# A decoder block on eight cores: the last own tiles' norm apart from their transposes, retention's chunk states spread, its last chunks transposed among the gate products, and a place of its own for a bias table

## The edit

It has five parts.

1. Tiles 10 to 15: the step `tp` becomes three, `sq` (ScalarE), `nm` (VectorE) and `tp` (TensorE and the evictions), behind the first, third and fifth of every five keys.
2. `ret_side` gets a new order, in which the steps `kv` stand apart from each other, and a second part with the last four transposes. That part is woven into the gate products which follow. Head 7 has both parts in the first attention pair.
3. The bias table of even heads gets a place that nothing of retention uses, so that head 0's is loaded after the start. The rotary scratch `ra`, `rb` moves to make room. Head 7's table is loaded ahead of `zT`.
4. The columns of gate1 are stored before head 1's table, those of gate2 after the store of `x1s`.
5. Tile 8 is transposed behind six up products.

```diff
+        ra, rb = (AA.alloc(F32, [128, 342]) for _ in range(2))
         assert AA.off <= RB
...
-        ra, rb = (AA.alloc(F32, [128, 342]) for _ in range(2))
+        assert AA.off <= 98624
...
-        BT = [AA.alloc(F32, [128, 3, 256]) for _ in range(2)]
+        BT = [carve(A_t, 98624, F32, [128, 3, 256]), AA.alloc(F32, [128, 3, 256])]
+        AA.off += 3072
...
-        n = 10
-        for j in range(4):
-            for tt in range(8):
-                start_plan.append(("key", j, tt))
-                if tt % 4 == 3 and n < 16:
-                    start_plan.append(("tp", n))
-                    n += 1
+        for i in range(32):
+            j, tt = i // 8, i % 8
+            start_plan.append(("key", j, tt))
+            n = 10 + i // 5
+            if n < 16 and i % 5 in (0, 2, 4):
+                start_plan.append(({0: "sq", 2: "nm", 4: "tp"}[i % 5], n))
...
-        def ret_side(h):
-            out = [("kt", h, 0), ("sc", h, 0), ("kt", h, 1), ("kv", h, 0), ("sc", h, 1), ("kv", h, 1), ("kt", h, 2),
...
+        def ret_side(h, which):
+            order = ("kt0 sc0 kv0 kt1 kv1 sc1 kv2 y0 kt2 kv3 sc2 kv4 y1 kv5 kv6 y2 zt00 kv7 y3 zt01 y4",
+                     "zt10 zt11 zt20 zt21")[which]
...
-            att_plan += woven(a, ret_side(2 * r - 1)) if r else a
-            att_plan += ret_main("g", 2 * r) + [("mod", 4 * r), ("mod", 4 * r + 1)]
+            g = ret_main("g", 2 * r)
+            att_plan += woven(a, ret_side(2 * r - 1, 0)) + woven(g, ret_side(2 * r - 1, 1)) if r else a + g
+            att_plan += [("mod", 4 * r), ("mod", 4 * r + 1)]
             att_plan += ret_main("v", 2 * r) + [("s0", 2 * r)]
-            att_plan += woven(ret_main("v", 2 * r + 1), ret_side(2 * r)) + [("s0", 2 * r + 1)]
-            att_plan += ret_main("g", 2 * r + 1) + [("mod", 4 * r + 2), ("mod", 4 * r + 3)]
+            att_plan += woven(ret_main("v", 2 * r + 1), ret_side(2 * r, 0)) + [("s0", 2 * r + 1)]
+            att_plan += woven(ret_main("g", 2 * r + 1), ret_side(2 * r, 1)) + [("mod", 4 * r + 2), ("mod", 4 * r + 3)]
...
-                return out[:4] + [("tp", 8)] + out[4:]
+                return out[:6] + [("tp", 8)] + out[6:]
...
             sp.dma_start(out=rotS, in_=din["rotS"]).then_inc(*E.up("rotS_in", "rotS", by=16))
+            sp.wait_ge(*E.on("MT"))
+            sp.dma_start(out=BT[0], in_=din["bt"][0]).then_inc(*E.up("bt0_in", "BT", 0, by=16))
...
-            for h in range(8):
+            sp.wait_ge(*E.on("later", 7))
+            sp.dma_start(out=gds[0].rearrange("c p -> p c"), in_=modc[:, 2, :],
...
+            for h in range(1, 8):
                 if h >= 2:
                     sp.wait_ge(*E.on("biased", h - 2, "halo", 0))
-                if h == 7:
-                    sp.wait_ge(*E.on("free", "proj", 3, "k", 1, 4))
-                    sp.wait_ge(*E.on("full", "proj", 3, "v", 15, 0))
-                    sp.dma_start(out=zT, in_=zTs.rearrange("a p t -> p a t")).then_inc(
...
```

More of the change, by code:

```diff
@@ L436, in ret_main @@
             return [("rp", it, q) for it in items for q in range(4)]
-        def ret_side(h):
-            out = [("kt", h, 0), ("sc", h, 0), ("kt", h, 1), ("kv", h, 0), ("sc", h, 1), ("kv", h, 1), ("kt", h, 2),
[L440 to L443, removed]
+        def ret_side(h, which):
+            order = ("kt0 sc0 kv0 kt1 kv1 sc1 kv2 y0 kt2 kv3 sc2 kv4 y1 kv5 kv6 y2 zt00 kv7 y3 zt01 y4",
+                     "zt10 zt11 zt20 zt21")[which]
+            return [(e.rstrip("0123456789"), h) + tuple(int(c) for c in e if c.isdigit()) for e in order.split()]
         qparts = [(i * 342, 342) for i in range(3)]
@@ L605, in tensor_program @@
             for e in start_plan:
+                if e[0] in ("sq", "nm"):
+                    continue
                 if e[0] == "mod1":
@@ L936, in vector_program @@
                             done += 1
-                elif e[0] == "tp":
+                elif e[0] in ("tp", "nm"):
                     tt = e[1]
                     seen = tt
[L940 to L943, removed]
+                    if e[0] == "nm" or tt < 10:
+                        dv.wait_ge(*E.on("rstd", 1, tt))
+                        dst = xh[:, tt, :] if tt < 8 else xn[tt % 2]
+                        dv.tensor_scalar(dst, xt[tt % 3], rstd[:, tt:tt + 1], None, ALU.mult).then_inc(
+                            *E.up("dve_norm", "normed", 1, tt))
                     if tt < 8:
@@ L969, in vector_program @@
                     dv.tensor_copy(kb[:, e[1] * 512:(e[1] + 1) * 512], ps).then_inc(*E.up("dve_key", "free", *e))
-                else:
+                elif e[0] == "mt":
                     _, i, u = e
@@ L1515, in sync_program @@
             sp.wait_ge(*E.on("zsout", 7))
-            for h in range(8):
+            sp.wait_ge(*E.on("later", 7))
+            sp.dma_start(out=gds[0].rearrange("c p -> p c"), in_=modc[:, 2, :],
+                         allow_slow_non_contiguous=True).then_inc(*E.up("gates_out", "gates_out", 0, by=16))
+            for h in range(1, 8):
                 if h >= 2:
                     sp.wait_ge(*E.on("biased", h - 2, "halo", 0))
-                if h == 7:
-                    sp.wait_ge(*E.on("free", "proj", 3, "k", 1, 4))
-                    sp.wait_ge(*E.on("full", "proj", 3, "v", 15, 0))
-                    sp.dma_start(out=zT, in_=zTs.rearrange("a p t -> p a t")).then_inc(
-                        *E.up("zT_in", "zTload", by=16))
-                sp.dma_start(out=BT[h % 2], in_=din["bt"][h]).then_inc(*E.up("bt%d_in" % (h % 2), "BT", h, by=16))
[L1526 to L1531, removed]
+                sp.dma_start(out=BT[h % 2], in_=din["bt"][h]).then_inc(*E.up("bt%d_in" % (h % 2), "BT", h, by=16))
+            sp.wait_ge(*E.on("free", "proj", 3, "k", 1, 4))
+            sp.wait_ge(*E.on("full", "proj", 3, "v", 15, 0))
+            sp.dma_start(out=zT, in_=zTs.rearrange("a p t -> p a t")).then_inc(*E.up("zT_in", "zTload", by=16))
+            sp.wait_ge(*E.on("gates_out", 0))
             sp.wait_ge(*E.on("full", "m", "ya", 7, 1, 2))
@@ L1552, in sync_program @@
                 sp.wait_ge(*E.on("x1out", t))
+            sp.wait_ge(*E.on("later", 31))
+            sp.dma_start(out=gds[1].rearrange("c p -> p c"), in_=modc[:, 5, :],
+                         allow_slow_non_contiguous=True).then_inc(*E.up("gates_out", "gates_out", 1, by=16))
+            sp.wait_ge(*E.on("gates_out", 1))
             sp.wait_ge(*E.on("full", "tp", 2, 8, 3))
```

6 lines of the change are left out of this document (3 added, 3 removed).

## What the kernel has to compute

```python
mod = silu(c) @ w_ada + b_ada                       # shift1, scale1, gate1, shift2, scale2, gate2
h = rms_norm(x, norm1_g) * (1 + scale1) + shift1
qa, ka, va, qr, kr, vr, gr, ga_logit, gb_logit = split(h @ w_in)
# 8 attention heads of 128: blocks of 256 keys, each query takes its own block and the top 3 past ones
ya = moba_attention(rms_norm(qa), rms_norm(ka), va, rel_bias) @ w_attn_br
# 8 retention heads, keys 128, values 256, in chunks:
#   inner = (q k^T * decay) v ;  state <- decay * state + (k * decay)^T v ;  cross = (q * decay) state
yr = (head_group_norm(retention(rotary(qr), rotary(kr), vr)) * silu(gr)) @ w_ret_br
x = x + gate1 * ((sigmoid(ga_logit) * ya + sigmoid(gb_logit) * yr) @ w_o)
h2 = rms_norm(x, norm2_g) * (1 + scale2) + shift2
val, gt = split(causal_depthwise_conv(h2 @ w_up, conv_w, conv_b))     # width 3, FFN 5632
out = x + gate2 * ((silu(gt) * val) @ w_down)
```

## Baseline

| | us |
|---|---|
| median of 3 runs | 2879.68 (2872.16 to 3231.25) |
| profiled execution | 2881.18 |
| its span on core 5, the slowest | 2879.6 |
| spans of the eight cores | 2854.8 to 2879.6 |
| TensorE busy | 2518.7 (87%) |
| VectorE busy | 1209.1 (42%) |
| ScalarE busy | 832.9 (29%) |
| TensorE's share of the chain that ended last | 77% |

### One profiled run, no edit

The page is one execution under the profiler, slowest core; times in us unless marked ns, Lnnn a source line. Parts: engine busy times, 40 slices in busy tenths (PEclk is TensorE's granted clock), DMA queues, the critical chain, the costliest instruction groups (busy, mean ns, idle before and its releaser), DMA issues.

```text
span 2879.6 us, 53525 instructions; the slowest of 8 cores (2854.8 to 2879.6 us)
## 1 busy us (share of the span) xinstructions
PE 2518.7 (87%) x20536; PEld 1890.3 (66%) x20536; DVE 1209.1 (42%) x2700; ACT 832.9 (29%) x1647; POOL 111.5 (4%) x201
## 2 busy tenths in 40 slices
PE   1268988878789699997899999797999999999999
PEld 1155575757576476775566667784666666678888
DVE  1245525252523366665512121565555555541111
ACT  2253232323234355463311110243333333320000
POOL 1000000000000000000000000000000000000000
PEclk9989998889999799998899999898999999999999
DMA  9972255454554524437345554254343443456563
GB/s 205 210 160 30 45 82 87 76 87 83 91 87 80 92 48 80 74 66 116 40 79 88 96 88 97 97 159 99 64 89 68 80 76 72 86 102 128 122 125 85
DMA packets 65828, 269.10 MB, mean 93 GB/s; under 512 B 8492, under 2 KB 31020, under 8 KB 38444
## 3 DMA queue, kind: packets, MB, share of 16 engines
q0 software_dynamic: 34128, 199.27, 41.2%
q1 hardware_dynamic: 31456, 66.41, 7.7%
HBM read 443.91 MB, written 21.01 MB: 161 GB/s over the span
## 4 chain that ended last, share of the span: by engine, by line
PE 77%; DMA 9%; DVE 9%; issue 2%; ACT 2%; another core or an unknown queue 1%; DVEq 0%; ACTq 0%; POOL 0%; SPq 0%; POOLq 0%
PE ps L578 33%; PE ps L889 11%; PE ps L665 6%; PE ps L687 6%; DMA slab<-w_ada 4%; PE ps L682 4%; PE ps L657 3%; PE ps L849 2%; PE ps L619 2%; PE ps L633 2%; DMA A<-xw 2%; PE ps L804 2%; PE ps L787 1%; DMA x1s<-A 1%
## 5 line engine op out<-in xcount | busy, mean ns | idle before, releaser
L578 PE MATMUL ps<-hT,slab 128*128 128x342 bf16 (+1 forms) x5568 | 817.1, 309 | 22.5 <-DVE hT L1232 17.1
L578 PEld LDWEIGHTS ps<-hT,slab 128*128 128x128 bf16 x5568 | 541.5, 97 | 296.7 <-issue 23.4
L889 PE MATMUL ps<-slab,A 128*128 128x256 bf16 x2816 | 307.6, 273 | 0.0
L889 PEld LDWEIGHTS ps<-slab,A 128*128 128x128 bf16 x2816 | 275.5, 98 | 31.9
L1474 ACT ACTIVATE hT<-ps,C 128x342 f32<-128x342 f32 (+1 forms) x264 | 168.0, 636 | 394.9 <-PE ps L578 298.7
L1230 DVE SCALAR_TENSOR_TENSOR hT<-ps,C,hT 128x342 f32<-128x342 f32 (+1 forms) x264 | 151.3, 573 | 266.0 <-ACT hT L1474 240.0
L665 PE MATMUL ps<-hT,slab 128*128 128x342 bf16 (+1 forms) x1216 | 253.8, 341 | 1.1 <-DVE A L1080 1.1
L687 PE MATMUL ps<-hT,slab 128*128 128x342 bf16 x1536 | 248.8, 318 | 1.2 <-DVE A L994 1.2
L687 PEld LDWEIGHTS ps<-hT,slab 128*128 128x128 bf16 x1536 | 151.6, 100 | 76.5 <-issue 1.7
L1419 ACT ACTIVATE A<-ps,C 128x512 bf16<-128x512 f32 (+1 forms) x216 | 143.4, 670 | 192.9 <-DVE ps L1123 138.3
L1055 DVE SCALAR_TENSOR_TENSOR A<-A,ps 128x342 f32<-128x342 f32 x96 | 49.1, 511 | 279.8 <-PE ps L578 275.6
(11 more groups left out here) (131 smaller groups left out, 2573.8 us busy)
## 6 DMA issues: line engine op xcount, KB each, us to landing
slab<-w_in POOLq DMA_DIRECT2D x56, 1024.0 KB, 10.9
slab<-w_ada POOLq DMA_DIRECT2D x48, 1024.0 KB, 19.5
slab<-w_up POOLq DMA_DIRECT2D x44, 1024.0 KB, 8.1
A<-xw SPq DMA_DIRECT2D x16, 1024.0 KB, 14.7
slab<-w_down POOLq DMA_DIRECT2D x16, 1024.0 KB, 9.1
A<-xw SPq DMA_DIRECT2D x9, 912.0 KB
x1s<-A SPq DMA_DIRECT2D x9, 912.0 KB
slab<-w_ret_br POOLq DMA_DIRECT2D x8, 1024.0 KB, 9.0
```

What stands on the lines that cost most here:

```text
L578: i = pe.matmul(ps[:, 0:w], sl[:, kc, m * 128:(m + 1) * 128], rhs(kc), start=kc == 0, stop=kc == nk - 1)
L889: i = pe.matmul(psb[t][:, 0:256], actT[:, kc, t * 128:(t + 1) * 128], sl[:, kk, :], start=kc == 0, stop=kc == NFC - 1)
```

## Measured

Faster: a run takes 2.7% less time than it did.

The changed kernel took 2800.0 us (median of four runs, 2795.4 to 2977.7) against 2879.8 us of the kernel before beside it: ratio 0.973 [0.970, 0.976], faster by over 2%. The forecast was 2782 us in a range of 2748 to 2820. The profiled execution took 2801.7 us, 79.5 less than before, where 98 were forecast. TensorE's busy time fell by 14.1 us and the rest came out of its waits.

A forecast was written before the change was run, and what follows sets the result against it. TensorE was taken as the bound, its waits coming off the end. Terms 20 + 30 + 27 + 21 + 0.7 + 0.6 - 1.2 = 98 us took the profiled 2881.2 to 2783, 2782 us on the median's scale; range 2748 to 2820.

The forecast's parts named there:

- Tiles: Tiles 10 to 15, key products to column sums: shorter waits for the norm, 100.3 to 80 us, 20 us gained.
- Retention: Retention heads: shorter waits and less lower clock, 30 us for four even heads and 27 us for three odd.
- lower-clock terms: Retention: TensorE's loss at 1.2 GHz falls from 5.2 to 2.0 us per even head, 7.2 to 3 per odd.
- the new 0.9: Retention: w_ada columns share a PSUM bank with the last transpose and wait for VectorE's eviction, about 0.9 us.
- Bias tables: Attention: head 7's table wait of 19.3 us and about 2 at the lower clock go, 21 us; head 0's table 0.7.
- Tile 8: Up products: two more fill the PSUM wait, but the ninth product waits for the tile; 1.2 us lost.
- The gate columns: Second gate store behind x1's store meets w_up loads not needed for 50 us: costs nothing.
- The gaps only move: Rival: VectorE bounds retention, so its gaps only move; 25 us there instead of 57, 2814 us, chance 0.16.
- the gaps vanish: Rival: waits of 82 us and lower clock of 40 go whole, tiles 30; 2745 us, chance 0.12.
- The half-clock rival: Rival: many short gaps keep TensorE at 1.2 GHz in gate and v products, a slower kernel, 2943 us; chance 0.02.
- DMA did take something back: Rival: zT comes late at the yz products or gate stores slow weight loads; 20 us lost, 2802 us, chance 0.10.
- The table load's drain: Odd heads' fourth gate product: skill's drain of about 1.38 us on the 1.28 load would cost 4 us; rejected.

The follow-up runs named there:

- b1: a1 with two empty places between the chunk states kv5 and kv6 behind the second output: 2758.7 and 2763.4 us, 0.961 of before.
- p2: The kernel before with part 2 alone (new retention order, last four transposes among the gate products): 2830.2 to 2833.6 us, ratio 0.984.
- p3: The kernel before with parts 3 and 4 alone (bias tables, rotary scratch, gate columns): 2864.6 and 2874.0 us.
- c1: b3 with the columns of gate2 stored ahead of the load of zT, as before the change: 2747.7 and 2752.4 us.
- b3: a1 with two empty places between kv5 and kv6 and two behind the last output of side 0: 2753.5 to 2755.8 us, 0.959 of before.
- r1: The kernel before with only the last four transposes moved among the gate products, other retention steps in old order: 2850.2 and 2853.1 us, 0.992.
- a2: The changed kernel with head 7's retention pressed into the first half of the first attention pair: 2790.9 to 2803.0 us, 0.973 of before.
- a1: The changed kernel with an empty place behind the last transpose, ahead of the w_ada columns: 2773.6 to 2796.1 us, 0.969 of before.
- b2: a1 with two empty places behind the last output of side 0: 2770.0 to 2779.0 us, 0.966 of before.

## Looking back

### Why the prediction was right, and the step that was not

- **Tiles**, 20 forecast, 26 measured. The waits of 1.5 us were right (1.2). Left over was less than I put in: the first tile waits 0.3 and not 3 us, and nothing runs at the lower clock, where I had kept 3 us.
- **Retention**, 57 forecast, 40 measured: the step that failed is the size of the lower-clock terms (even heads 5.2 to 2.0 us, odd 7.2 to 3). The waits were right nearly one by one: they fell by 34.1 us, and my terms sum to 32.3 (4.4 for each of four even heads, the new 0.9 taken off, and 4.9 for three odd). At the lower clock these terms lose 42 us before and 17 after, 25 of gain. Measured are 38 before and 33 after (half of the table's last column), and the busy time shows 5.7: the start was right, what I left standing was half of what stood. The prediction has no row for the 2.0 and the 3; they shrink more than its waits do. The lower level goes with the single long waits, and the new order left seven of 3.4 to 4.3 us where they were. b1 shows it: with the waits' sum nearly unchanged, 13.7 us came back once those of the even heads were split. The reason that p2's theory gave, that I had taken the slowest pair of heads for all, does not hold: the waits of all heads together fell as forecast.
- **Bias tables**, 22.3 with head 7's order forecast, 19.5 measured. The table's wait is gone and zT was in time. The pair's wait for head 7's store is longer on some cores.
- **Tile 8**, -1.2 forecast, +0.7 alone. The ninth product waits as worked out; the two products in the gap pay for it.
- **The gate columns**, forecast at nothing, cost about 4 to 6 us in the output stage (3.6 in after, 6.3 in p3, 5.7 between c1 and b3). I had weighed the late store against w_up loads of the same core, not against the neighbour.
- **Rivals.** "The gaps only move" had 25 us for retention and "the gaps vanish" 82 and more; the measured 40 lies between the first and the forecast. The half-clock rival named the right mechanism, which ran here to some 2.8 us a v run and not to whole runs. What I held against it, that 0.52 us before the columns leave the next run at full speed, is true of some runs only: the eight q matmuls at 432.57 before took 2.44 us. DMA did take something back, at another place than I had it. The table load's drain of the Trainium skill, "ScalarE: Activation LUTs", section What ACT_TABLE_LOAD costs, does not show: the fourth gate product waits 2.1 us, less than the 2.5 that I had with the load's 1.28 alone. On that core the normalisation (L1360) ends at 445.99, the load runs from 446.00 to 447.28, and the SiLU (L1336) starts at 447.30.
- **Luck.** The tiles gave 6 us more than forecast and so hid a third of what retention lacked.

### What to carry to other kernels

Price a wait by its length, not only by its sum: here two waits of 1.7 us cost what they last, and one of 3.4 took the lower clock on top, so spread the waits that can't be removed. An empty place in a woven order is a cheap tool for it, and for bringing the last step of a part clear of what waits for its result (one such place took 29 us off the medians of two stages, and the kernel's runs went from 2795 to 2802 down to 2774 to 2796). Half of that came from a store that now leaves ahead of a weight load and not right behind it: see which transfer goes first where one of them is waited for. When a transfer is moved, look at what the neighbour core is transferring at that time.

### What the runs showed of the hardware

- In b1 waits of 1.74 and 1.77 us, and even one of 2.30, were followed by matmuls at 2.4 GHz; the waits of 3.42 and 4.30 us in after by 1.2 GHz. A wait of 2.12 us in after was followed by 1.2 GHz too, and so was one of 0.55 us before.
- A store of 513 KB that left 0.4 to 0.9 us behind the load of a 1 MB slab landed after 14 to 29 us in the kernels with the new transposes (after, p2, r1, a2); one that left 1.4 to 2.0 us ahead of it, after 3 to 9 us (a1, b1, b2, b3, c1).
- A store of 8 KB in 4-byte elements took 11.4 to 11.8 us to land in b3, on the four cores whose record has the landing. It fell together with 6 to 12 us more for the store of x1 on the neighbour core.
